# Expert weights in transfers of two pieces in place of one

**Trace summary.** One profiled execution on the slowest core, in us unless ns is written; L12 is line 12 of the kernel. 1 busy time (PEld: TensorE's weight loads), 2 busy tenths in 40 slices (PEclk: granted clock), 3 DMA queues, 4 the chain that ended last, 5 costly groups with the idle time before them and its releaser, 6 DMA issues.

```text
span 1506.9 us, 21417 instructions
## 1 busy us (share of the span) xinstructions
PE 1437.8 (95%) x7157; PEld 1054.0 (70%) x7157; DVE 1273.0 (84%) x1234; ACT 1054.8 (70%) x961; POOL 185.7 (12%) x192
## 2 busy tenths in 40 slices
PE   6999987879999999999999999999999999999993
PEld 5999766736777777777777777777777777777772
DVE  4344377479999999999999999999999999999995
ACT  4456342447777877778787878787878777787875
POOL 4000140151000111000000000000011100000000
PEclk9999997669999999999999999999999999999997
DMA  7411412169999999999999999999999999999994
GB/s 226 124 57 57 149 54 70 42 244 339 382 379 378 371 374 363 376 369 375 371 377 372 379 372 377 371 374 372 376 372 368 374 362 380 364 364 380 385 357 161
DMA packets 170325, 464.78 MB, mean 308 GB/s; under 512 B 13957, under 2 KB 27921, under 8 KB 170017
## 3 DMA queue, kind: packets, MB, share of 16 engines
q1 hardware_dynamic: 157240, 430.99, 76.8%
q0 software_dynamic: 9072, 24.01, 7.0%
q10 hardware_dynamic: 3976, 9.34, 1.8%
HBM read 447.90 MB, written 23.59 MB: 313 GB/s over the span
## 4 chain that ended last, share of the span: by engine, by line
PE 89%; DVE 4%; DMA 2%; issue 2%; ACT 1%; DVEq 1%; ACTq 1%; POOL 0%; POOLq 0%; SPq 0%
PE ps L1737 85%; PE ps L1740 4%; DMA ring<-in_x_prompt 0%; DMA slot_rows<-reg_t,entry_at 0%; DMA xhat_rows<-reg_w 0%; DMA acc_rows<-reg_a,pass_tok 0%; DVE ring_r L451 0%; ACT ring L1135 0%; DVE reg_w L1465 0%; POOL slot_rows L675 0%; DVE ring_r L1178 0%; DVE ring L1728 0%; ACTq L756 0%; DVE ring L1442 0%; DVE reg_b L1438 0%
## 5 line engine op out<-in xcount | busy, mean ns | idle before, releaser
L1737 PE MATMUL ps<-ring_r,reg_z_r 128*96 128x512 f32 x4608 | 1098.3, 395 | 0.0
L1737 PEld LDWEIGHTS ps<-ring_r,reg_z_r 128*96 128x96 f32 x4608 | 736.8, 162 | 309.6 <-issue 0.4
L1062 ACT ACTIVATE ring_r<-ring 128x2048 fp32r<-128x2048 f32 x387 | 735.9, 1915 | 168.3 <-PE ps L1737 164.2
L451 DVE TENSOR_TENSOR ring_r<-ring,ring_r 128x2048 fp32r<-128x2048 f32 x355 | 797.8, 2284 | 52.0 <-ACT ring_r L1062 51.9
L736 POOL DMA_INDIRECT acc_rows<-reg_a,pass_tok x32 | 49.3, 1542 | 998.9 <-ACT reg_a L1079 932.6
L1737 PE MATMUL ps<-reg_a_r,ring_r 128*128 128x264 f32 (+1 forms) x576 | 110.2, 286 | 0.0
L1737 PE MATMUL ps<-ring_r 128*128 128x256 f32 (+3 forms) x372 | 101.9, 323 | 0.0
L1737 PEld LDWEIGHTS ps<-reg_a_r,ring_r 128*128 128x128 f32 x576 | 90.6, 188 | 2.4 <-issue 2.2
L1085 ACT ACTIVATE reg_z_r<-ps 128x384 fp32r<-128x384 f32 x130 | 59.0, 480 | 38.3 <-PE ps L1740 38.3
L1665 DVE TENSOR_TENSOR ring_r<-ring,ring_r 128x1024 fp32r<-128x1024 f32 x64 | 77.7, 1214 | 0.0
L1737 PEld LDWEIGHTS ps<-ring_r 128*128 128x128 f32 (+1 forms) x372 | 67.7, 184 | 7.7 <-issue 0.5
(11 more groups left out here) (330 smaller groups left out, 926.3 us busy)
## 6 DMA issues: line engine op xcount, KB each, us to landing
ring<-in_w_gate SPq DMA_DIRECT2D x131, 1024.0 KB, 7.5
ring<-in_w_up SPq DMA_DIRECT2D x128, 1024.0 KB, 6.1
ring<-in_w_down SPq DMA_DIRECT2D x128, 1024.0 KB, 8.7
ring<-in_w_in SPq DMA_DIRECT2D x9, 1024.0 KB, 6.7
ring<-in_w_out SPq DMA_DIRECT2D x4, 1024.0 KB, 5.0
ring<-in_x_prompt SPq DMA_DIRECT2D x4, 512.0 KB, 8.9
reg_a<-in_x_prompt SPq DMA_DIRECT2D x4, 512.0 KB, 6.5
xhat_rows<-reg_w ACTq DMA_DIRECT2D x4, 512.0 KB, 2.7
```

The costliest lines, as they stand in the source:

```text
L451: return eng.tensor_tensor(rest_r(k), w, rounded_r(k).bitcast(F32), ALU.subtract)
L1062: act.activation(rounded_r(k), ring[:, slot_of(k), :], ACT.Copy).then_inc(hi_ready, 1)
L1737: return pe.matmul(out, lhsT, rhs, start=start, stop=stop, skip_group_check=True)
```

**Old kernel.**

| | before |
|---|---|
| median of 3 runs | 1508.89 us (1506.41 to 1509.22) |
| the profiled execution: time / span | 1508.62 us / 1506.9 us |
| TensorE matmul busy | 1437.8 us (95%) |
| VectorE busy | 1273.0 us (84%) |
| ScalarE busy | 1054.8 us (70%) |
| chain that ended last, share of TensorE | 89% |
| HBM over the span | 313 GB/s |
| moved in the 40 slices, those of the experts | about 340 to 385 GB/s |

**Computes.**

```python
def expert_block(args):
    xb, e = args
    g = xb @ w_gate[e] + b_gate[e]
    u = xb @ w_up[e] + b_up[e]
    g = jnp.minimum(g, SWIGLU_LIMIT)
    u = jnp.clip(u, -SWIGLU_LIMIT, SWIGLU_LIMIT)
    h = (u + 1) * (g * jax.nn.sigmoid(SWIGLU_ALPHA * g))
    return h @ w_down[e] + b_down[e]
```

**Modification.** Two neighbouring pieces are loaded by one transfer of 2 MB into two neighbouring slots: six transfers an expert in place of twelve. A transfer is issued when both slots are free, and one semaphore for each pair of slots counts the landing. After the last expert four pieces are loaded ahead in place of three. The pieces, the ring of eight slots and all arithmetic stay as they are.

```diff
-        piece_in = [sem(f"piece_in_{s}") for s in range(RING)]
+        pair_in = [sem(f"pair_in_{s}") for s in range(RING // 2)]
...
-                    for k in range(2 * N_PIECE):
+                    for k in range(0, 2 * N_PIECE, 2):
...
                         if m == 1:
-                            chunks, columns = slice(4 * (q % 2), 4 * (q % 2) + 4), slice(512 * (q // 2), 512 * (q // 2) + 512)
+                            chunks, columns = slice(0, KC), slice(512 * (q // 2), 512 * (q // 2) + 512)
                         else:
-                            chunks, columns = slice(2 * q, 2 * q + 2), slice(0, D)
-
-                        alone(sp, pieces_used, used + (k + N_FIRST - RING + 1))
-                        sp.dma_start(ring[:, slot_of(k), :].rearrange("p (c n) -> p c n", c=4 if m == 1 else 2),
+                            chunks, columns = slice(2 * q, 2 * q + 4), slice(0, D)
+
+                        alone(sp, pieces_used, used + (k + N_FIRST - RING + 2))
+                        at = slot_of(k) * PIECE
+                        sp.dma_start(flat[:, at:at + 2 * PIECE].rearrange("p (c n) -> p c n", c=8 if m == 1 else 4),
                                      w[:, bass.ds(pair * 2 + k // N_PIECE, 1), chunks, columns
-                                       ].rearrange("p e c n -> p (e c) n")).then_inc(piece_in[slot_of(k)], 16)
+                                       ].rearrange("p e c n -> p (e c) n")).then_inc(pair_in[slot_of(k) // 2], 16)
...
-            for k in range(AHEAD):
-                alone(sp, pieces_used, turns * N_PIECE + (k + N_FIRST - RING + 1))
...
+            for k in range(0, AHEAD + 1, 2):
+                alone(sp, pieces_used, turns * N_PIECE + (k + N_FIRST - RING + 2))
...
-                act.wait_ge(piece_in[slot_of(k)], p48 + 16 * (k // RING + 1))
+                act.wait_ge(pair_in[slot_of(k) // 2], p48 + 16 * (k // RING + 1))
                 act.wait_ge(pieces_used, p12 + (g - HIS + 1))
```

More of the change, by code:

```diff
@@ L567, in _ @@
                     load_experts(again * NE)
-            for k in range(AHEAD):
-                alone(sp, pieces_used, turns * N_PIECE + (k + N_FIRST - RING + 1))
-                sp.dma_start(ring[:, slot_of(k), :].rearrange("p (c n) -> p c n", c=2),
-                             a["w_gate"][0][0].rearrange("(c p) n -> p c n", p=P)[:, 2 * k:2 * k + 2, :]
-                             ).then_inc(piece_in[slot_of(k)], 16)
+            for k in range(0, AHEAD + 1, 2):
+                alone(sp, pieces_used, turns * N_PIECE + (k + N_FIRST - RING + 2))
+                at = slot_of(k) * PIECE
+                sp.dma_start(flat[:, at:at + 2 * PIECE].rearrange("p (c n) -> p c n", c=4),
+                             a["w_gate"][0][0].rearrange("(c p) n -> p c n", p=P)[:, 2 * k:2 * k + 4, :]
+                             ).then_inc(pair_in[slot_of(k) // 2], 16)
             alone(sp, pieces_used, all_used)
```

**After the run.** Change in run time: +4.4%.

The kernel became slower: 1574.84 us median (1568.08 to 1579.35) against 1507.82 us before (four runs of each), a ratio of 1.0441 with a 95% interval of 1.042 to 1.0463. The profiled execution's span went from 1506.9 to 1569.4 us.

What follows compares the result with a forecast made beforehand. TensorE was taken to bound the expert loop; 0 to 0.1 us of waits an expert, 0 to 3 us over 32 experts, added to 1508.9 us, gave 1510 us, range 1504 to 1534 us.

Steps and rivals of the forecast that it cites:

- what bounds the loop, and where it is tight: Expert loop: TensorE's matmuls fill 1098.3 us and wait for nothing; tightest at pieces 10 and 11, slack about zero.
- the least time of a pair: Loading a pair: a lone piece's 5.0 us plus 2.6 us for the second piece, at least 7.6 us.
- should land about when its second piece does now: Transfer queue: a pair behind a backlog lands about when its second piece did before; down pieces took 8.7 us.
- 0.6 us of slack behind piece 10: Between the split hidden activations (829.57 us) and TensorE's product on them (830.20 us): 0.6 us absorb pairs late by tenths.
- the price of the slow side: Piece 10: pairs land in 9 to 10 us, TensorE loses 0.5 to 1 us an expert, about 1530 us; slower 0.43.

**Why the prediction was wrong.**

I forecast 1510 us with a range of 1504 to 1534 us; the kernel takes 1575 us, against 1508 us before. Pieces are numbered 0 to 11 in an expert: 0 to 3 are gate, 4 to 7 up, 8 to 11 down weights. The product of piece 8 is the first that needs the hidden activations.

**The main cause.** With pairs, requests go out one piece later, and a piece can be used only when its neighbour has landed too. Together these two make the weights late for ScalarE, which rounds them; ScalarE then keeps the hidden activations waiting behind it in its program, and TensorE stands still for them 1.46 us an expert (45.4 us in 31 waits, against one of 2.0 us before). An expert takes 37.6 us in place of 35.5 us; not all of these 2.1 us show as waits, and from start to start the place ahead of the product of piece 8 accounts for 50 of the 65 us. Each of the two alone costs some 6 us: with late requests but single landings the kernel took 1513.8 us, with requests as before but common landings 1514.3 us, and with both, yet still in transfers of 1 MB, 1567.8 us.

**Right: what bounds the loop, and where it is tight.** TensorE set the pace with the weights close behind, and pieces 10 and 11 had no slack to give. With these two alone loaded singly, and all others in pairs, TensorE's wait on the hidden activations fell to 7.2 us, and the kernel took 1541.5 us.

**Right: the least time of a pair.** From a lone piece's 5.0 us and 2.6 us for one more megabyte I took at least 7.6 us for a pair; the shortest in the loop took 7.6 us.

**Wrong, and this step decided: that a pair behind a backlog "should land about when its second piece does now".** I took the 8.7 us from request to landing of a down piece for the pair as well. The step holds only if the pairs before it leave the same backlog as single pieces did. With only the last down pair as a pair it was true: that pair landed in 8.5 us, and the kernel took 1513.7 us. With all as pairs every request is late, and the queue is a piece behind. SyncE's request of the down pair ahead of the last one in the kernel after, and then its requests of pieces 10 and 11 before, each with its time to landing:

```profile
L556 SPq DMA_DIRECT2D ring<-in_w_down x1: 373/373/373, 797.4 to 797.4; - x1
...
DMA to landing us min/median/max: 11.2/11.2/11.2
...
L554 SPq DMA_DIRECT2D ring<-in_w_down x1: 373/373/373, 815.2 to 815.2; - x1
...
DMA to landing us min/median/max: 8.7/8.7/8.7
...
L554 SPq DMA_DIRECT2D ring<-in_w_down x1: 373/373/373, 818.0 to 818.0; - x1
...
DMA to landing us min/median/max: 8.5/8.5/8.5
```

At 802.9 us, when the last down pair is requested, the pair before it (requested at 797.4 us, 11.2 us to land) is still 5.7 us from landing. Before, at the same event (818.0 us), it was piece 10, half of what is now the last pair, that was 5.9 us from landing, and only piece 11 was left to come. So one more piece of 2.6 us stands in the queue, and the pair takes 10.8 us, where piece 11 took 8.5 us. I changed one transfer in my mind and left those ahead of it as the trace had them.

**Wrong: that 0.6 us of slack behind piece 10 would absorb the lateness.** The slack is as I read it, but the lateness was not tenths. Before, ScalarE began piece 10 3.52 us ahead of the product of piece 8 (826.68 and 830.20 us); now it begins 1.55 us ahead of the moment when TensorE is ready for that product (813.81 us, and 816.82 - 1.46 = 815.36 us). Of the 2 us between, 0.5 us are absorbed and 1.46 us are TensorE's wait.

**Too small: the price of the slow side.** I named the right way for it to be slower, pairs that land in 9 to 10 us with ScalarE over 1 us late at piece 10, and gave it 1530 us, by a loss of 0.5 to 1 us an expert; it was 2.1 us. A closed loop gives the size, from one request for pieces 10 and 11 to the next expert's: 10.8 us from request to landing, 3.1 us over ScalarE and VectorE, 23.5 us of TensorE until the next such request, together 37.4 us, against the 35.5 us that an expert takes when TensorE alone sets the pace. The same sum sorts the other runs: with 8.2 us for the first of two singly landing pieces it is 34.8 us, with 8.6 us for a common landing of pieces requested as before, or 8.5 us for the lone pair, at most 35.2 us, all below 35.5 us, and all three kernels stayed within 7 us of the kernel before. These are medians or single landings; where the lone pair took 9.65 us, the sum is above 35.5 us and TensorE did wait.

**What the loop does not explain.** It is not the only path that pairs lengthen. With the hidden activations rounded ahead of piece 10, so that the loop no longer runs through that piece's landing, the kernel still took 1540.6 us, and ScalarE's waits for up pairs rose from 13.2 to 44.4 us. Why some up pairs come so late (one took 13.0 us there, requested 2 us ahead of the indirect DMAs that add rows and gather tokens) was not tried. Of the last 6 us of the three nearly unhurt kernels, TensorE's waits for the split of the hidden activations hold a part: 7.4 us with the lone pair, 4.9 us with the common landing, 3.1 us with the late request, against 2.0 us before. The rest is open, and so is whether a 2 MB transfer adds something of its own: 1567.8 us with 1 MB transfers and 1574.8 us with pairs are not told apart by their intervals.

The Trainium skill, in "SBUF — State Buffer", section "The DMA setup-cost knee", advises, for transfers that bound the time, to coalesce them into the largest possible, since each pays some 2 us that don't grow with its bytes. Here TensorE bounded the loop, and the fixed part was hidden already: a lone piece took 5.0 us to land, yet one was loaded every 35.5 / 12 = 2.96 us. With twelve requests an expert the DMAs moved 373 GB/s through the loop, with six 353 GB/s. By the page's fit a second megabyte adds 2.4 us (an estimate); here the second of two back-to-back pieces landed 2.6 us after the first, which is close.

**What to carry to other kernels.**

When transfers are merged, two things move: the request, which waits for the last slot to come free, and the first use, which waits for the last byte. Take both off the slack, and work the landing out with the whole queue changed, not with one transfer changed in an otherwise old trace. Then close the loop: from request over landing and use to the next request of the same kind; if that sum is longer than the pace of the bounding engine, the sum is the new pace, each time round (here 37.4 us against 35.5 us).

**What the runs showed of the hardware that was not expected.**

How long a transfer took to land followed the queue ahead of it more than its own size. The same 2 MB pair, requested on the same event, took 8.5 us behind single pieces and 10.8 us behind pairs; the least that a pair took was 7.6 us, against 5.0 us for a lone piece of 1 MB. A down piece of 1 MB, with the same bytes in all, landed 8.7 us after its request behind single pieces and 10.7 us behind pairs. So a stream that averages 373 GB/s, with slices at 400 to 430 GB/s, still has landing times that depend on when the requests come.

The stream is slower while the indirect DMAs of GpSimd run, in both kernels: from 811 to 820 us of the kernel before it moved 295 GB/s and from 820 to 840 us 404 GB/s; in the kernel after it moved 295 GB/s from 834 to 842 us. The first down pieces are on their way just then, which may be why they take 8.7 us where gate pieces take 7.5 us and up pieces 6.1 us; no run took the indirect DMAs away.
